# A hybrid decoder step on 8 cores: S5 tables partly by GpSimd in Begin, and g's stores on two queues

**Trace summary.** One profiled execution on the slowest core, in us unless ns is written; L12 is line 12 of the kernel. 1 busy time (PEld: TensorE's weight loads), 2 busy tenths in 40 slices (PEclk: granted clock), 3 DMA queues, 4 the chain that ended last, 5 costly groups with the idle time before them and its releaser, 6 DMA issues.

```text
span 887.0 us, 23901 instructions; the slowest of 8 cores (878.2 to 887.0 us)
## 1 busy us (share of the span) xinstructions
PE 766.9 (86%) x8246; PEld 520.8 (59%) x8246; DVE 586.4 (66%) x1157; ACT 490.4 (55%) x927; POOL 281.1 (32%) x383
## 2 busy tenths in 40 slices
PE   0576599999999997997999999999999898989775
PEld 0355456675757565574756576775757565664532
DVE  4877836738575854859475676848686866767655
ACT  3283665626456653646555566728466665644535
POOL 8300312212224354444212232222314454541301
PEclk9888879999899988999999999999899999997888
DMA  8994282837248446539863583231315345251222
GB/s 184 194 218 118 38 148 71 151 74 104 91 96 170 119 119 139 161 78 189 249 149 134 153 192 74 87 86 48 128 27 134 95 156 130 73 161 20 63 61 105
DMA packets 112804, 106.14 MB, mean 120 GB/s; under 512 B 78400, under 2 KB 87504, under 8 KB 112288
## 3 DMA queue, kind: packets, MB, share of 16 engines
q1 hardware_dynamic: 98944, 67.41, 26.3%
q0 software_dynamic: 11728, 33.28, 21.6%
q10 hardware_dynamic: 2016, 3.93, 1.5%
HBM read 91.82 MB, written 34.02 MB: 142 GB/s over the span
## 4 chain that ended last, share of the span: by engine, by line
PE 60%; DVE 13%; DMA 8%; issue 8%; ACT 4%; SPq 3%; POOL 2%; DVEq 1%; ACTq 0%; POOLq 0%
PE P_bank L385 42%; PE Q_bank L385 15%; DMA scr_g<-g 3%; SPq L1138 2%; DVE wout L785 2%; DMA gF<-scr_g 2%; DMA kb_sb<-kb 2%; PE P_bank L437 1%; DMA SB<-scr_v 1%; DVE attG L1416 1%; DVE xo L1534 1%; POOL rs L1715 1%; DMA s5p<-zca 1%; DVE gb L1447 1%; DVE SA L1919 1%
## 5 line engine op out<-in xcount | busy, mean ns | idle before, releaser
L385 PE MATMUL P_bank<-hT,win 128*128 128x256 bf16 x2432 | 294.4, 278 | 6.7 <-DVE xo L1534 5.0
L385 PEld LDWEIGHTS P_bank<-hT,win 128*128 128x128 bf16 x2432 | 235.3, 100 | 47.2 <-issue 9.4
L385 PE MATMUL P_bank<-wout,mixT 128*128 128x512 bf16 x504 | 130.2, 417 | 10.4 <-DVE mixT L1429 6.9
L385 PE MATMUL P_bank<-win,hT 128*128 128x512 bf16 (+1 forms) x512 | 102.5, 352 | 1.0 <-ACT vtok L1356 1.0
L385 PEld LDWEIGHTS P_bank<-wout,mixT 128*128 128x128 bf16 x504 | 50.6, 105 | 81.9 <-issue 38.3
L1715 POOL TENSOR_TENSOR rs<-rs,sz 128x512 f32<-128x512 f32 x48 | 65.8, 1371 | 83.5 <-ACT rs L1343 80.8
L1399 DVE TENSOR_TENSOR hT<-P_bank,pp 128x1024 bf16<-128x1024 bf16 x32 | 39.2, 1224 | 54.8 <-PE P_bank L437 54.8
L385 PEld LDWEIGHTS P_bank<-win,hT 128*128 128x128 bf16 x512 | 50.6, 103 | 37.8 <-issue 14.4
L1622 DVE SCALAR_TENSOR_TENSOR mixT<-Q_bank,pp,rs 128x256 bf16<-128x256 f32 x96 | 41.9, 477 | 43.7 <-POOL rs L1715 43.7
L1660 POOL CAST SbH<-S 128x192 bf16<-128x192 f32 x48 | 17.5, 365 | 147.4 <-DVE S L1459 147.4
L1689 POOL TENSOR_TENSOR zz<-zz,ga 128x512 f32<-128x512 f32 x16 | 18.8, 1177 | 125.7 <-DVE ga L1576 125.6
(11 more groups left out here) (303 smaller groups left out, 1540.5 us busy)
## 6 DMA issues: line engine op xcount, KB each, us to landing
xt<-xp SPq DMA_DIRECT2D x16, 512.0 KB, 8.8
xo<-xp SPq DMA_DIRECT2D x16, 512.0 KB, 6.0
y<-xo SPq DMA_DIRECT2D x16, 512.0 KB, 5.2
xt<-y SPq DMA_DIRECT2D x16, 512.0 KB, 4.0
win<-w_in POOLq DMA_DIRECT2D x14, 512.0 KB, 15.1
xo<-y SPq DMA_DIRECT2D x14, 512.0 KB, 4.9
yp<-xo SPq DMA_DIRECT2D x14, 512.0 KB, 2.7
wout<-w_out POOLq DMA_DIRECT2D x8, 512.0 KB, 12.4
```

The source lines that it names most:

```text
L385: return pe.matmul(out, lhsT=lhsT, rhs=rhs, start=start, stop=stop, skip_group_check=True)
```

**Starting point.**

| | before |
|---|---|
| time, median of 3 | 892.24 us (889.21 to 893.52) |
| profiled execution | 888.1 us, span 887.0 us (core 5; cores 878.2 to 887.0) |
| PE busy | 766.9 us (86%) |
| DVE, ACT, POOL busy | 586.4, 490.4, 281.1 us |
| TensorE busy, 0 to 130 us | 74.9 us |
| TensorE busy, 130 to 840 us | 661.2 us |
| TensorE busy, 840 to 887 us | 30.8 us |

**Computes.**

```python
def s5_ssm(u, A_re, A_im, B_re, B_im, C_re, C_im, D, log_dt, x0_re, x0_im):
    dt = jnp.exp(log_dt.astype(f32))[:, None]
    mag = jnp.exp(lr * dt)
    ab_re, ab_im = mag * jnp.cos(li * dt), mag * jnp.sin(li * dt)
    ...
    bb_re = co_re[..., None] * Br - co_im[..., None] * Bi
    bb_im = co_re[..., None] * Bi + co_im[..., None] * Br
    ...  # x_t = A x_{t-1} + B u_t, by an associative scan
    y = C_re x_re - C_im x_im + D * u
def mixer_layer(...):
    ...
    y_c = jax.nn.gelu(y_c.reshape(bsz, t, C_WIDTH))                                # this is g
    y_c = y_c * jax.nn.sigmoid(y_c @ w_glu.astype(f32) + b_glu.astype(f32))
    o_c = y_c * jax.nn.silu(zc)
```

**Modification.** GpSimd makes l = 1's C powers in Begin and then l = 0's B powers, in steps of 128x512, while VectorE makes the rest; VectorE makes all of l = 0's C table at the end of iteration 0; ScalarE copies and VectorE finishes l = 0's taps at earlier places of iteration 1; in the last block six output-projection chunks of block 14 stand ahead of `pe_attG`; of the eight stores of g, four are issued by ScalarE.

```diff
         def pe_tB(l):
-            pe.wait_ge(sm["tab"], cnt[("PB", l)])
+            if l == 1:
+                pe.wait_ge(sm["tab"], cnt[("PB", l)])
+            else:
+                pe.wait_ge(sm["ptab"], cnt[("PB", l)])
...
+        def ptt(out, a, b, op):
+            if cnt["ptab"]:
+                pool.wait_ge(sm["ptab"], cnt["ptab"])
+            pool.tensor_tensor(out=out, in0=a, in1=b, op=op).then_inc(sm["ptab"], 1)
+            cnt["ptab"] += 1
+        pA, pB = flat(zz)[:, 0:512], ga[:, :]
...
+        def pool_tables_C(l):
+            CA, CS = par(l, 2), par(l, 3)
+            ai, nsar = v9l(l, 3), v9l(l, 0)
+            pool.wait_ge(sm["tab"], cnt["small"])
+            pool.wait_ge(sm["big%d" % l], 16)
+            for q in range(4):
+                gs = slice(q * 4, q * 4 + 4)
+                ptt(s4(pA, 4), pf(nsar[:, gs, 1:9], 16), over(CA[:, gs, :], 4), ALU.mult)
+                ptt(s4(pB, 4), pf(ai[:, gs, 1:9], 16), over(CS[:, gs, :], 4), ALU.mult)
+                ptt(tC[:, gs, 1:9, :], s4(pA, 4), s4(pB, 4), ALU.subtract)
+            cnt["PC"] = cnt["ptab"]
+        def pool_tables_B(l):
+            ar, sai = v9l(l, 4), v9l(l, 1)
+            mixf = flat(mixT)
+            pool.wait_ge(sm["tab"], cnt[("b", l)])
+            for q in range(4):
+                gs = slice(q * 4, q * 4 + 4)
+                ptt(s4(pA, 4), pf(ar[:, gs, 0:8], 16), over(Bb[:, gs, :], 4), ALU.mult)
+                ptt(s4(pB, 4), pf(sai[:, gs, 0:8], 16), over(Bs[:, gs, :], 4), ALU.mult)
+                if q == 0:
+                    pool.wait_ge(*Q.filled("tB", (1, 7)))
+                ptt(mixf[:, q * 512:(q + 1) * 512], pA, pB, ALU.add)
...
         def sp_g(a):
-            for j in range(8):
+            for j in range(4):
                 sp.dma_start(out=scr_g[a % 2][:, :, :, j, :].rearrange("k g c n -> c (k g) n"),
                              in_=g2[j * 16:(j + 1) * 16, :, :]).then_inc(sm["g_wr"], 16)
+        def act_g(a):
+            act.wait_ge(*Q.emptied("y", a))
+            if a >= 2:
+                act.wait_ge(sm["g_rd"], 16 * (a - 1))
+            for j in range(4, 8):
+                act.dma_start(out=scr_g[a % 2][:, :, :, j, :].rearrange("k g c n -> c (k g) n"),
+                              in_=g2[j * 16:(j + 1) * 16, :, :]).then_inc(sm["g_wr"], 16)
...
         tables_rot()
+        tables_b(1)
+        tables_sq(1)
+        tables_sgnC(1)
         tables_B(1)
-        tables_C(1, (0, 1))
+        tables_b(0)
+        pool_tables_C(1)
+        pool_tables_B(0)
...
# ScalarE's list
+            if a == NB - 1:
+                act_g(a)                  # behind act_glu(o)
...
-            if it == 0:
-                act_K(1)
+            if it <= 1:
+                act_K(1 - it)             # behind act_logs(b), ahead of act_x(x)
...
             if it == 1:
-                act_K(0)
                 act_C2(0)
...
+            if 0 <= a < NB - 1:
+                act_g(a)                  # behind act_zc(b), at the iteration's end
# VectorE's list
-            if it == 1:
-                tables_C(0, (1,))         # stood ahead of dve_glu and the states
...
-            if it == 0:
-                tables_end(1)
+            if it <= 1:
+                tables_end(1 - it)        # behind dve_hscan(b)
...
-            if it == 1:
-                tables_end(0)             # stood behind dve_qk(b)
...
             if it == 0:
-                tables_B(0)
-                tables_C(0, (0,))
+                tables_sq(0)
+                tables_C(0, (0, 1))
# TensorE's list
+            if a == NB - 1:
+                pe_out(o, 0, ((0, 6),))
             if ina:
                 pe_attG(a)
             if a == NB - 1:
                 pe_s_sm(1)
-                pe_out(o, 0, ((0, 6),))
                 pe_y(a)
```

More of the change, by code:

```diff
@@ L241, in pm @@
             return ap.unsqueeze(1).broadcast_to([sh[0], n] + sh[1:])
-        names = ["kload", "prm0", "prm1", "big0", "big1", "kf", "tmag", "tsin", "trot", "kcopy", "w2load", "wgload", "gfload", "tab", "out_r", "out_C", "out_C2", "out_B", "out_T", "tabinB", "tabinC", "tT_in", "tzero",
+        names = ["kload", "prm0", "prm1", "big0", "big1", "kf", "tmag", "tsin", "trot", "ptab", "kcopy", "w2load", "wgload", "gfload", "tab", "out_r", "out_C", "out_C2", "out_B", "out_T", "tabinB", "tabinC", "tT_in", "tzero",
                  "w0_rb", "w1_rb", "w0_out", "w1_out", "wcast", "x_in0", "x_in1", "xo_in0", "xo_in1", "y_out0", "y_out1", "state_out",
@@ L258, in build @@
         Q = Ring(nc, es, "Q", 5)
-        cnt = {"tab": 0}
+        cnt = {"tab": 0, "ptab": 0}
         def plan_tB(l):
@@ L413, in pe_tK @@
         def pe_tK(l):
-            pe.wait_ge(sm["tab"], cnt[("C9", l)])
+            if l == 1:
+                pe.wait_ge(sm["ptab"], cnt["PC"])
+                pe.wait_ge(sm["tab"], cnt["sgnC"])
+            else:
+                pe.wait_ge(sm["tab"], cnt[("C9", l)])
+                pe.wait_ge(sm["tab"], cnt["sq0"])
             for j in range(4):
@@ L894, in build, with tables_b @@
         kts = flat(rs)[0:16, :].bitcast(BF16)
[L896 to L899, removed]
+        Bb, Bs = s3(agf[:, 0:256]), s3(agf[:, 256:512])
+        def tables_b(l):
+            BA, BS = par(l, 0), par(l, 1)
             t1, t2 = s3(ahf[:, 0:256]), s3(ahf[:, 256:512])
@@ L908, in tables_B, with tables_sq @@
             tt(Bs, t1, t2, ALU.subtract)
+            cnt[("b", l)] = cnt["tab"]
+        def tables_sq(l):
             if l == 0:
@@ L912, in tables_B @@
             tn(dve.tensor_copy(out=sq[:, 0, 0:256], in_=agf[:, 0:256]))
+            cnt["sq%d" % l] = cnt["tab"]
+        def tables_B(l):
+            tmpA, tmpB = W[:, 1824:2848], W[:, 2848:3872]
             ar, sai = v9l(l, 4), v9l(l, 1)
@@ L918, in tables_B, with tables_sgnC @@
                 tt(s4(tmpB, 8), pf(sai[:, gs, 0:8], 16), over(Bs[:, gs, :], 8), ALU.mult)
-                if l == 0 and hf == 0:
-                    dve.wait_ge(*Q.filled("tB", (1, 7)))
                 tt(mixf[:, hf * 1024:(hf + 1) * 1024], tmpA, tmpB, ALU.add)
             cnt[("PB", l)] = cnt["tab"]
+        def ptt(out, a, b, op):
[4 more added lines that the diff above has]
+        pA, pB = flat(zz)[:, 0:512], ga[:, :]
+        def tables_sgnC(l):
+            tw(dve)
+            dve.wait_ge(sm["big%d" % l], 16)
+            tn(dve.tensor_scalar(out=tC[:, :, 0, :], in0=par(l, 2), scalar1=sgn, scalar2=-1.0, op0=ALU.mult, op1=ALU.mult))
+            cnt["sgnC"] = cnt["tab"]
+        def pool_tables_C(l):
[20 more added lines that the diff above has]
+                ptt(mixf[:, q * 512:(q + 1) * 512], pA, pB, ALU.add)
+            cnt[("PB", l)] = cnt["ptab"]
         def tables_C(l, halves):
@@ L989, in sp_T @@
                 sp.dma_start(out=tb_B, in_=flat(tB)).then_inc(sm["out_B"], 16)
-                sp.wait_ge(sm["tab"], cnt[("C9", 1)])
+                sp.wait_ge(sm["ptab"], cnt["PC"])
+                sp.wait_ge(sm["tab"], cnt["sgnC"])
                 sp.dma_start(out=tb_C, in_=flat(tC)).then_inc(sm["out_C"], 16)
@@ L1560, in dve_s5 @@
                 dve.wait_ge(sm["trot"], 16)
+                dve.wait_ge(sm["ptab"], cnt["ptab"])
             if a == 8:
```

**Estimate beforehand.** TensorE was taken to bound the middle of the span, waiting for tables in the first 130 us. The sum 6 - 3 - 1 = +2 us gave 894 us, 882 to 903 in 8 cases of 10.

**After the run.** Faster: a run takes 0.64% less time than it did.

The changed kernel takes 885.16 us, the median of 7 runs; the kernel before, run beside it, 893.52 us. The ratio is 0.9936 with a 95% interval of 0.9906 to 0.9965: 5.7 us less, between 3.1 and 8.4 us. (Both medians hold disturbed runs, the ratio doesn't, so the ratio is the figure to use.) The forecast was 894 us with a range of 882 to 903: the time lies in the range, but the sum pointed to 2 us more.

What follows compares the result with a forecast made beforehand.

Steps and rivals of the forecast that it cites:

- a loss of 17 us in Begin and iteration 0: 14 us for l = 1's B table in Begin and 3 us for VectorE's scans beside GpSimd in iteration 0.
- gains of 15 us behind it: 6 us at l = 0's B table, 5 in iteration 1, 3 in the last block, 1 from splitting g's stores.
- If they alternate, that table comes about 14 us later.: Begin: VectorE and GpSimd take turns at SBUF; GpSimd's 12 steps, 14.1 us, delay l = 1's B table and TensorE.
- GpSimd's next 12 steps run beside VectorE's scans of iteration 0: some 3 us more.: Iteration 0: GpSimd's second 12 steps block a few VectorE operations, estimated at some 3 us more.
- Up to 115 us the sum is 14 + 3 - 6 - 5 = 6 us longer.: Begin to iteration 1: the two losses of 14 and 3 us outweigh gains of 6 and 5 us.
- The two gains: l = 0's B table no longer waited for, 6 us; earlier taps and half a C table less in iteration 1, 5 us.
- In the last block ... about 3 us back.: Last block: 4.3 us of output matmuls move from ahead of y into a TensorE wait, about 3 us back.
- Splitting g's stores ...: 1 us back.: All blocks: split stores save issue time, but TensorE seldom waits for gF and ScalarE pays four issues: 1 us back.

**Why the prediction failed in its direction.**

The forecast was 894 us, the sum of a loss of 17 us in Begin and iteration 0 and gains of 15 us behind it, so 2 us more than before. Measured were 885.16 us against 893.52, by the ratio 0.9936 a gain of 5.7 us. The main cause is that GpSimd's steps in Begin cost the critical table 9.3 us and not 14, so that the gains outweigh it: 1.6 us are won up to the first g and 2.5 in the last block.

**What the gain consists of.** Here g is S5's output, written once for each of the 16 blocks. The largest sure part is the new order of the last block, six output chunks put ahead of attention's matmuls into time in which TensorE waits anyway: with it alone the kernel took 889.44 us against 892.7 (ratio 0.9961, 0.9939 to 0.9983), and in the five kernels that have it (the change, and four with another part of it moved or left out) the last g follows the one before in 13.0 us on average, in the three without it in 15.5: 2.5 us. The second is the new way of the tables (GpSimd makes l = 1's C and l = 0's B powers, and l = 0's taps come earlier): alone it took 888.38 us against 892.7 (ratio 0.9966, 0.9936 to 0.9995), and the first g comes at 136.1 to 136.6 us in the five kernels with it, at 137.7 to 138.1 in the three without: means of 136.3 and 137.9. That is 1.6 us, what is left of a loss of 9.4 us in Begin (from 43.1 to 52.5 us, mean of the cores) and larger gains behind it. The milestones of both parts add to 4.1 us, as much as the profiled spans differ, 887.0 against 883.0 us. The ratios of the two kernels with one part each multiply to 0.9927, where the whole change has 0.9936. What of the measured 5.7 us lies beyond 4.1 is within the interval of 3.1 to 8.4 and isn't assigned.

**"If they alternate, that table comes about 14 us later."** This is the step that failed: GpSimd's 12 steps of 1.18 us beside VectorE's making of l = 1's B table. The mechanism was right and the term too large: VectorE and GpSimd do hold each other up, and l = 1's B table came 9.3 us later on the core of the profile. When GpSimd's steps were made to wait until that table was done, it was back at 43.6 us, and a VectorE operation of 128x1024 took 1.23 us again instead of 1.9 to 2.1. The prediction charged VectorE with the full duration of 12 GpSimd steps, 14.1 us. The rows give 8.9: six operations of 128x1024 took 12.4 us instead of 7.9 with five GpSimd steps begun among them, 0.9 us for each. The small operations ahead of them took 8.5 us instead of 3.6; 0.5 of that is an operation that the change put ahead, and 4.4 us come from seven steps of GpSimd, 0.6 us each. So a step of GpSimd doesn't hold VectorE for all of its recorded duration. That short operations lose less because part of them fits into the pause of 0.14 us between two dependent GpSimd steps is a guess.

The Trainium skill, "SBUF — State Buffer", section "Who interferes with whom", says that only the port pair shared by VectorE and GpSimd causes contention, and that it is an exclusive lock. Among the cases it names is a VectorE operation with two SBUF inputs against a GpSimd operation that reads SBUF, and the trace agrees: 0.42 us became 1.10 for a tensor_tensor of 128x256. The trace doesn't show the lock held for the whole recorded duration: VectorE's operations of 128x1024 and the GpSimd steps between them ran at a common step of 2.0 to 2.2 us, where their undisturbed durations, 1.23 and 1.05 to 1.26 us, add to 2.3 to 2.5. A VectorE operation with one input in PSUM went on at 0.41 us beside a GpSimd step of 1.53 us.

**"GpSimd's next 12 steps run beside VectorE's scans of iteration 0: some 3 us more."** It was 0.9 us. Single operations were slowed as forecast (the long scan took 2.07 us instead of 1.76, two products 1.68 and 1.81 instead of 0.96 and 0.95), but only some stood on TensorE's way; TensorE's distance from the turn of l = 1's table to the next block's transposes grew from 21.6 to 22.5 us.

**"Up to 115 us the sum is 14 + 3 - 6 - 5 = 6 us longer."** The two gains were right: the wait for l = 0's B table is gone (6.5 us back), and from the first S5 matmul to the first g, where the taps come sooner, the kernel won 5.2 us. At the output of block 0's attention, near 112 us, it was 2.7 us ahead and not 6 behind; 1.4 of that went again by the first g, in a wait of 1.41 us for ScalarE's copies. The clock took its part on the way. From 88.8 to 93 us, behind a wait of 2.3 us, TensorE was granted 0.66 of full speed where it had 1.00 in the like place before; 16 matmuls took 3.00 us instead of 1.92, which is 1.1 of the 1.2 us lost between the turn of l = 0's table and the states of block 0. Against that the turn itself ran at 1.00 instead of 0.50, but won nothing, as ScalarE's copies bound: from the turn to the first S5 matmul it is 5.1 us in both kernels. Measured at the first g, the loss of 9.3 and 0.9 and the gains made 1.4 us less, not 6 us more.

**"In the last block ... about 3 us back."** For the output matmuls put ahead this was right: 2.8 us on the core of the profile, 2.3 in the mean of the cores. As the prediction said, the y matmuls now wait for the end of GpSimd's part of the scan. With the order alone the distance fell by 2.8 in the mean; the split of g's stores takes 0.6 of it back (13.24 us against 12.65, the means of three kernels with the split and two without), because ScalarE's four issues, 1.86 us in all, stand ahead of a copy that TensorE then waits for, and on 16 of 24 cores the moved matmuls ran in 3.9 to 4.4 us instead of 2.5 to 2.8. **"Splitting g's stores ...: 1 us back."** On the core of the profile the waits of TensorE for gF fell from 8.7 to 3.4 us in all, but from the first g to the 15th the four kernels with the split took 691.4 us on average and the four without 692.4, with 1 to 2 us of scatter from kernel to kernel. With all stores back on SyncE the kernel took 886.78 us against 892.3 (ratio 0.9960, 0.9938 to 0.9982), which is not clear of the whole change's 0.9936. This term remains open.

With 9.3 and 0.9 in the place of 14 and 3 the sum of the prediction is 9.3 + 0.9 - 6 - 5 - 3 - 1 = -4.8 us, the right side and inside the interval of 3.1 to 8.4 us less. The first of the two terms makes 4.7 of the 6.8 us that the sum moved. The last 1 us is one that no run shows.

**What to carry to other kernels.**

When two engines take turns at a port, price the loss from pairs of rows in which both are already at it, not as the sum of their durations: here a GpSimd step of 1.2 us cost VectorE 0.6 to 0.9. Moving the helper's work behind the critical table only pays if the helper's own result has slack; with the 12 steps started after that table the wait moved from one table to the next, and the first S5 matmul came at the same 87.6 us. No run leaves l = 1's C table to VectorE and gives GpSimd only l = 0's B table, for which TensorE didn't wait in the changed kernel. In the last block of an in-order pipeline, look for matmuls that stand ahead of the last chain's first link, and put them into a wait that TensorE has anyway: one move of 4.3 us of matmuls gave 2.5 us. And look at what stands behind a moved DMA issue on its new engine: four issues on ScalarE, 1.86 us in all, cost the last block 0.6 us.

**What the runs showed of the hardware.**

A cast and a tensor_scalar of 128x256 on VectorE, each with a single tensor input in SBUF, were held beside GpSimd's steps just as the two-input operations were: 0.96 us instead of 0.29, and 1.23 instead of 0.35. VectorE operations of 128x1024 and GpSimd steps of 128x512 ran in turn at one of each in 2.0 to 2.2 us, less than the sum of their undisturbed durations, 1.23 and 1.05 to 1.26 us. While TensorE stood without a matmul for 18.7 us, its granted clock from 40 to 53 us was 0.50, the level of 1.2 GHz. Behind a wait of 2.3 us it was 0.66 in a stretch of 4.2 us. In the last block 12 matmuls of 128x512 took 2.75 us at a clock of 1.00 and 4.27 us at a mean of 0.63. A wait of 0.4 us ahead of them left them at 2.5 to 2.8 us on all 16 cores, one of 1.5 to 1.6 us on only 8 of 24.
